# Encoder block on 8 cores: residual transposed by DMA, head 2 with separate sums

## The edit

It has three parts. (1) TensorE's transposes and ScalarE's copies of x1 are gone; SyncE issues eight DMA transposes per half, one of 128 tokens (512 KB of bf16) after each cast, from SBUF to SBUF, and the up-projection of tile t waits for the four of its tile. (2) Head 2 uses the extra matmuls on the diagonal blocks alone; its other blocks take the penalty from the exponential's bias and a factor per query at the emptying of the sums, so that each tile has three sets of sums ("all" for the diagonal, "lo", "hi"). The evacuation code, unchanged, treats "all" with plain copies and "lo" and "hi" with eight multiply-adds each. (3) SyncE's first loads (tables, lambdas, gain, gate bias) wait until the second quarter of the first x tile has landed.

```diff
--- before.py
+++ after.py
@@ -32,7 +32,9 @@
 B_RAMP, B_ROWS, B_BEHIND, B_SLOPE, B_END = 0, 1024, 1408, 1664, 2752
 
 
+
 FLAT = 3
+STEEP = 2
 
 HEADS = (7, 6, 5, 4, 3, 2, 1, 0)
 N_E = 10
@@ -74,6 +76,9 @@
             else:
                 all_of = made["diag"] + made["lo"] + made["hi"]
                 order = {"all": [(x, x["q"]) for x in all_of]}
+                if h >= STEEP:
+                    order = {"all" if cat == "diag" else cat: [(x, x["q"]) for x in made[cat]]
+                             for cat in ("diag", "lo", "hi")}
                 steps += all_of
             for cat, parts in order.items():
                 if not parts:
@@ -404,7 +409,7 @@
         ld_lnG, ld_lnB, stored = sem("ld_lnG"), sem("ld_lnB"), [sem("stored%d" % i) for i in range(2)]
         agg_done, var_done, root_done = sem("agg_done"), sem("var_done"), sem("root_done")
         dve_step, vn_done, mixed, merge_done = sem("dve_step"), sem("vn_done"), sem("mixed"), sem("merge_done")
-        squared = sem("squared")
+        squared, turned = sem("squared"), [sem("turned%d" % i) for i in range(2)]
         ln1_gain, ln1_done, ln2_gain, ln2_done, cast_done = (
             sem("ln1_gain"), sem("ln1_done"), sem("ln2_gain"), sem("ln2_done"), sem("cast_done"))
 
@@ -542,7 +547,7 @@
                         for x in steps:
                             x["begun"] = x["begun"] or x["pos"] == s["pos"]
                     apart, own = s["kb"] - 4 * s["t"], s["cat"] == "diag"
-                    ramp = s["h"] < FLAT
+                    ramp = s["h"] < STEEP or (own and s["h"] < FLAT)
                     for c in range(2):
                         mm = h.matmul(out=scoreb[e % 2][:, c, 0:128 * (q1 - q0)],
                                       lhsT=kt[c * 64:(c + 1) * 64, s["kb"] * 128:(s["kb"] + 1) * 128],
@@ -681,17 +686,6 @@
                         mm = h.matmul(out=bank[bk][:, gi * 128:(gi + 1) * 128], lhsT=vn[:, b, g_ * 128:(g_ + 1) * 128],
                                       rhs=WsT[:, g_, :], start=True, stop=True)
                     mm.then_inc(grouped, 1)
-
-                def transposes(k, t):
-                    for b in range(4):
-                        for half in range(2):
-                            bk = open_bank(("x1t", k, t, b, half), "act")
-                            h.wait_ge(cast_done, 8 * k + 4 * t + b + 1)
-                            for c in range(8):
-                                tr = h.transpose(out=bank16[bk][:, c * 128:(c + 1) * 128],
-                                                 in_=x1b[:, t, b, (8 * half + c) * 128:(8 * half + c + 1) * 128],
-                                                 identity=ident)
-                            tr.then_inc(grouped, 1)
 
 
                 mixes = {2: [(0, 0)], 3: [(1, 0)], 4: [(2, 0)], 5: [(3, 0)], 6: [(4, 0)], 7: [(5, 0)],
@@ -767,14 +761,12 @@
                             tall(lambda b: ("o", k, t, ct, b), "dve", merged_block, range(4), two)
                             slot_end[two[0][0]] = first + 1
                             slot_end[two[1][0]] = plan.n
-                            if t == 1 and ct == 2:
-                                transposes(k, 0)
                     for qd in range(4):
                         up = []
 
                         def up_group(i, fi, t):
-                            if qd == 0 and i in (0, 6) and fi == 0:
-                                h.wait_ge(freed["act"], plan.of["x1t", k, t, 3, 1][2])
+                            if qd == 0 and i == 0 and fi == 0:
+                                h.wait_ge(turned[t], 64 * (k + 1))
                             wv = up[i][1].rearrange("p (c n) -> p c n", c=16)
                             square_no[k, qd, 2 * i + fi, t] = len(square_no) + 1
                             wide(("up", k, qd, 2 * i + fi, t), "act", wv[:, :, fi * 128:(fi + 1) * 128], xC[:, t, :, :], 16)
@@ -785,7 +777,6 @@
                             for fi in range(2):
                                 up_group(i, fi, 0)
                         if early:
-                            transposes(k, 1)
                             for i in range(early):
                                 for fi in range(2):
                                     up_group(i, fi, 1)
@@ -934,6 +925,8 @@
 
             @block.sync
             def _(h):
+
+                h.wait_ge(ld_xq[0][1], 16)
                 h.dma_start(out=tabs, in_=tabs_d).then_inc(ld_tabs, 16)
                 h.dma_start(out=lamt.rearrange("p a b -> p (a b)"),
                             in_=lam4.rearrange("a b -> (a b)").partition_broadcast(128)).then_inc(ld_lam, 16)
@@ -968,6 +961,12 @@
                     h.dma_start(out=lnG, in_=ln1_g[0, :].partition_broadcast(128)).then_inc(ld_lnG, 16)
                     h.wait_ge(grouped, plan.of["sg", k, 15, 1][0])
                     h.dma_start(out=at(128 * K, [4, 2048], F32), in_=x_v[:, 8 * k + 4:8 * k + 8, :]).then_inc(ld_x32[1], 16)
+
+                    for t in range(2):
+                        for b in range(4):
+                            h.wait_ge(cast_done, 8 * k + 4 * t + b + 1)
+                            h.dma_start_transpose(out=xC[:, t, :, b * 128:(b + 1) * 128],
+                                                  in_=x1b[:, t, b, :]).then_inc(turned[t], 16)
                     h.wait_ge(ln1_gain, 8 * (k + 1))
                     h.dma_start(out=lnG, in_=ln2_g[0, :].partition_broadcast(128)).then_inc(ld_lnG, 16)
                     h.wait_ge(ln1_done, 8 * (k + 1))
@@ -1084,15 +1083,6 @@
                             h.wait_ge(grouped, plan.of["o", k, 0, 3, 3][0])
                         h.activation(out=x1b[:, t, b, :], in_=x32[4 * t + b], func=AF.Copy).then_inc(cast_done, 1)
 
-                    def copy_x1(t):
-                        for b in range(4):
-                            for half in range(2):
-                                done, bk, _ = plan.of["x1t", k, t, b, half]
-                                h.wait_ge(grouped, done)
-                                h.activation(out=xC[:, t, 8 * half:8 * half + 8, b * 128:(b + 1) * 128],
-                                             in_=bank16[bk].rearrange("p (a b) -> p a b", a=8),
-                                             func=AF.Copy).then_inc(freed["act"], 1)
-
                     def relu(qd, f, t):
                         done, bk, _ = plan.of["up", k, qd, f, t]
                         n = square_no[k, qd, f, t] - 1
@@ -1104,7 +1094,6 @@
                     deviations(0, 4)
                     for b in range(4):
                         cast(0, b)
-                    copy_x1(0)
                     relu(0, 0, 0)
                     relu(0, 1, 0)
                     deviations(4, 8)
@@ -1112,7 +1101,6 @@
                         cast(1, b)
                         for f in fs:
                             relu(0, f, 0)
-                    copy_x1(1)
                     for qd in range(4):
                         if qd == 0:
                             for f in range(12):
@@ -1447,18 +1435,18 @@
     tabs = np.zeros((128, T_END), dtype=np.float64)
     for h in range(NH):
 
-        before, after = 511, 0
+        before, after = (511, 0) if h >= FLAT else (0, 511)
         for apart in range(-12, 4):
-            if h < FLAT:
+            if h < STEEP:
                 tabs[:, T_LO + (apart + 12) * 8 + h] = SLOPES[h] * 128 * min(apart, 0)
-            else:
+            elif h >= FLAT or apart < 0:
                 tabs[:, T_LO + (apart + 12) * 8 + h] = (SLOPES[h] * (128 * apart + p - before))[:, 0]
         for apart in range(1, 32):
-            if h < FLAT:
+            if h < STEEP:
                 tabs[:, T_HI + (apart - 1) * 8 + h] = -SLOPES[h] * 128 * max(apart - 4, 0)
-            else:
+            elif h >= FLAT or apart >= 4:
                 tabs[:, T_HI + (apart - 1) * 8 + h] = (-SLOPES[h] * (128 * apart + p - after))[:, 0]
-        for qb in range(4 if h >= FLAT else 0):
+        for qb in range(4 if h >= STEEP else 0):
             tabs[:, T_QLO + qb * 8 + h] = (-SLOPES[h] * (128 * qb + p - before))[:, 0]
             tabs[:, T_QHI + qb * 8 + h] = (SLOPES[h] * (128 * qb + p - after))[:, 0]
     return tabs.astype(np.float32)
```

## The program it belongs to

```python
# D 2048, SEQ 4096, 8 heads, two softmax maps each, d_ff 8192
proj = x @ w_in
q, k = two maps of 64 per head; v: 128 per head
s = einsum(q, k) * 64**-0.5
w = softmax(s - slope_h*|t-s|)[map 0] - lam * softmax(...)[map 1]   # slope_h = 2**-(h+1)
attn = rms_norm(w @ v) * sub_gain * (1 - lambda_init)
sg   = u * (W_s @ layer_norm(gelu(v_sg)) + b_s)                     # in chunks of 128 tokens
merged = sigmoid(gate0) * (attn @ w_branch_attn) + sigmoid(gate1) * (sg @ w_branch_sg)
x1  = layer_norm(ALPHA * x + merged @ w_o)
out = layer_norm(ALPHA * x1 + square(relu(x1 @ w_up)) @ w_down)
```

## Baseline

| | |
|---|---|
| median of the runs | 4113.9 us |
| the profiled execution, its own time | 4113.03 us |
| its span on the slowest core | 4111.5 us |
| TensorE busy | 4039.8 us (98%) |
| VectorE / ScalarE busy | 1211.2 us (29%) / 1152.5 us (28%) |
| software DMA queue, share of 16 engines | 42.5% |
| granted TensorE clock, mean | 0.997 |
| share of the chain: up, gate, u (L659) / down, output, v (L671) | 40% / 30% |
| issue of one 128x512 matmul in the chain (55.25 us for 256) | 216 ns |
| head 2 | about 1001 to 1113 us |
| first half's transposes | 1730 to 1734 and 1789 to 1793 us |

### One profiled run, no edit

One profiled execution on the slowest core, in us unless ns is written; L12 is line 12 of the kernel. 1 busy time (PEld: TensorE's weight loads), 2 busy tenths in 40 slices (PEclk: granted clock), 3 DMA queues, 4 the chain that ended last, 5 costly groups with the idle time before them and its releaser, 6 DMA issues.

```text
span 4111.5 us, 66940 instructions; the slowest of 8 cores (4106.3 to 4111.5 us)
## 1 busy us (share of the span) xinstructions
PE 4039.8 (98%) x26870; PEld 2083.3 (51%) x26870; DVE 1211.2 (29%) x2087; ACT 1152.5 (28%) x1426; POOL 181.9 (4%) x348
## 2 busy tenths in 40 slices
PE   7999999999999999999999999999999999999998
PEld 4666666666654444444444444444444444444443
DVE  0123223233345222532112122562125312121227
ACT  0377778887652111120100001021110300001010
POOL 1000000000000000000000000000000000000000
PEclk9999999999999999999999999999999999999999
DMA  9614426031166444953434436584449543434342
GB/s 158 96 29 77 67 40 101 6 62 30 33 113 128 77 78 77 194 109 72 80 75 76 78 73 106 118 195 88 82 72 180 110 90 72 81 74 81 74 82 82
DMA packets 63528, 361.21 MB, mean 88 GB/s; under 512 B 6912, under 2 KB 11392, under 8 KB 28928
## 3 DMA queue, kind: packets, MB, share of 16 engines
q0 software_dynamic: 49536, 303.01, 42.5%
q1 hardware_dynamic: 13696, 53.92, 4.3%
HBM read 638.92 MB, written 20.97 MB: 160 GB/s over the span
## 4 chain that ended last, share of the span: by engine, by line
PE 96%; DVE 1%; issue 1%; ACT 1%; DMA 1%; POOL 0%; DVEq 0%; ACTq 0%; POOLq 0%
PE ps L659 40%; PE ps L671 30%; PE ps L584 8%; PE ps L507 8%; PE ps L504 5%; PE ps L547 5%; DMA sb_arena<-w_qkv 1%; PE ps L556 0%; ACT sb_arena L1005 0%; PE ps L691 0%; PE ps L566 0%; DVE sb_arena L1179 0%; ACT sb_arena L1092 0%; PE ps L600 0%; DVE sb_arena L1300 0%
## 5 line engine op out<-in xcount | busy, mean ns | idle before, releaser
L659 PE MATMUL ps<-sb_arena 128*128 128x512 bf16 x7680 | 1668.9, 380 | 12.4 <-ACT sb_arena L1092 9.5
L671 PE MATMUL ps<-sb_arena 128*128 128x512 bf16 x5632 | 1217.9, 379 | 0.0
L659 PEld LDWEIGHTS ps<-sb_arena 128*128 128x128 bf16 x7680 | 751.3, 98 | 917.5 <-issue 20.7
L671 PEld LDWEIGHTS ps<-sb_arena 128*128 128x128 bf16 x5632 | 551.0, 98 | 664.0
L1005 ACT ACTIVATE sb_arena<-ps,sb_arena 128x1024 bf16<-128x1024 f32 (+3 forms) x770 | 731.5, 1006 | 205.0 <-PE ps L547 145.2
L1102 ACT ACTIVATE sb_arena<-ps 128x512 f32<-128x512 f32 x256 | 152.0, 596 | 1379.5 <-PE ps L659 1379.5
L584 PE MATMUL ps<-sb_arena 128*128 128x129 bf16 x5774 | 394.8, 220 | 5.8 <-DVE sb_arena L1179 5.1
L584 PEld LDWEIGHTS ps<-sb_arena 128*128 128x128 bf16 x5774 | 338.6, 98 | 84.0 <-issue 58.2
L1324 DVE TENSOR_TENSOR sb_arena<-sb_arena 128x512 bf16<-128x512 f32 x256 | 176.4, 692 | 683.0 <-ACT sb_arena L1102 683.0
L507 PE MATMUL ps<-sb_arena 128*128 128x512 bf16 (+1 forms) x1408 | 347.0, 382 | 28.0 <-DMA sb_arena<-xt 22.5
L1336 DVE TENSOR_TENSOR sb_arena<-sb_arena,ps 128x512 f32<-128x512 f32 x192 | 131.8, 686 | 449.3 <-PE ps L671 449.3
(11 more groups left out here) (76 smaller groups left out, 1163.6 us busy)
## 6 DMA issues: line engine op xcount, KB each, us to landing
sb_arena<-w_up POOLq DMA_DIRECT2D x64, 1024.0 KB, 8.8
sb_arena<-w_dn POOLq DMA_DIRECT2D x64, 1024.0 KB, 8.8
sb_arena<-xt POOLq DMA_DIRECT2D x88, 512.0 KB, 13.2
sb_arena<-w_gate POOLq DMA_DIRECT2D x32, 1024.0 KB, 11.2
sb_arena<-w_o POOLq DMA_DIRECT2D x32, 1024.0 KB, 23.9
sb_arena<-w_br POOLq DMA_DIRECT2D x16, 1024.0 KB, 9.6
sb_arena<-x_own SPq DMA_DIRECT2D x4, 4096.0 KB, 38.1
out<-sb_arena SPq DMA_DIRECT2D x16, 1024.0 KB, 4.5
```

Source lines behind the costliest of these rows:

```text
L659: mm = h.matmul(out=bank[bk], lhsT=w[:, c, :], rhs=x[:, c, :], start=(c == 0), stop=(c == n_c - 1))
L671: mm = h.matmul(out=bank[banks[b]], lhsT=source(8 * k + c, b), rhs=wv[:, c, :], start=(k == 0 and c == 0), stop=(k == 1 and c == 7))
```

## A guess before measuring

The prediction took TensorE, busy 98% of the span, as the bound. Its terms gave 4113.9 - 23.8 + 4 - 6 = 4088 us, stated as 4091 because the transposes' rate was not in the trace; range 4078 to 4118.

## On the chip

Change in run time: +0.88%.

| | before | after |
|---|---|---|
| median of the runs | 4113.9 us | 4167.9 us |
| the profiled execution | 4113.03 us | 4144.86 us |
| span on the slowest core | 4111.5 us | 4143.3 us |
| ratio after / before | | 1.0088, 95% interval 1.0062 to 1.0113 |

The change made the kernel slower by about 0.9%. The ratio leaves out executions in which some cores ran at a lower clock, and the median in the table does not; the profiled execution is an undisturbed one.

The account below looks back on a forecast made before the run.

Parts of the forecast that it names:

- tile 0 in time: Up-projection of each half: tile 0's DMA transposes have 28 us, at 3 us per 512 KB, perhaps twice that beside weights.
- all waits: New waits of TensorE for the DMA transposes: 2 us per half, 4 us in all.
- The strongest rival: Up-projections: transposes several times slower beside a full weight stream, waits over 18 us per half, 4125 us; no own chance given.
- Tile 1 near its limit: Tile 1's up-projection: its last cast ends at 1779.90, columns wanted at about 1785.7, 6 us later.
- 23.8 us removed: Turning the residual on TensorE: 3.57 us plus 8.33 us with the wait for ScalarE's copies, in each of two halves.
- Head 2: Attention's head 2: 9 us of ramp matmuls saved, 3 us back for VectorE draining seven more sets of sums, net 6 us.
- Tables later: Start of the kernel: the first 70 us stay bound by the same bytes, so 0 us gained.

## Review

### Why the prediction was wrong

**The main cause.** The forecast was 4091 us, measured were 4144.9 us. The DMA transposes of tile 0 are issued while a backlog of weight loads fills the DMA engines, and they get through only when it has drained. The first 512 KB took 65.6 us to land, against 4.3 us for the same transfer in tile 1. The up-projection, which needs all four, was held back 30.1 us in the first half and 32.2 us in the second: 62.3 us, more than all that was saved. With the loads of w_up held back until the four had landed, the kernel took 4091.1 us and the wait for tile 0 was gone; with only the fifth and later loads held, 4106.1 us and a wait of 11.4 us; with none held, 4144.9 us and 30.1 us.

**The step that failed: tile 0 in time.** The prediction gave tile 0's transposes 28 us, expected them in time, and put 4 us into its sum for all waits; measured were 62.3. It read the full DMA engines (share 1.02, 172 GB/s) and turned that rate into 3 us for 512 KB, perhaps twice that. But where the engines are already full, 172 GB/s is what the others move, and a newcomer gets only its share. The packets show how small that was. The hardware queue grew from 13696 to 46976 packets, 2080 for each of the 16 transposes, about 252 B each, or 130 on each of 16 DMA engines if they are spread evenly. Between 1720 and 1730 of the changed kernel, 240 packets of a transpose went through and 240 of weights: one for one, but 0.06 MB against 1.70 MB. At 97.2% of 16 engines' 10 us a weight packet occupies an engine for 0.65 us, so 130 turns would take about 84 us (an estimate from these counts). The stream of weights ended before that, at 1760.7, and only then did the rest get through: between 1758 and 1761 the hardware queue moved 1,092 packets, more than in the 45 us before them. The page "DMA: Bandwidth & Descriptors" of the Trainium skill says, in its section "Queues, rings and completion order", that each DMA engine takes turns between the queues that have work, one whole packet at a time; this trace agrees with 240 packets against 240.

The kernel before shows the same turns, with a plain load of x on the hardware queue beside the weights (1660 to 1670, core 0):

```profile
q0 software_dynamic: 146, 1.06, 62.4%
q1 hardware_dynamic: 145, 1.19, 38.8%
```

There the packets are large on both sides, so equal turns gave equal bytes. It is the size of its packets that left the transpose 0.06 of 1.76 MB.

**The issue itself blocks.** The prediction counted only transfer time. In the busy stretch the issuing instruction held SyncE's sequencer for 44.2 us, then 21.1 us, until 1761.2; in quiet ones 1.3 to 2.9 us. So the third and fourth transposes could not even queue up before the weights had landed. What this adds to the slow packets, no run separates.

**The strongest rival was the right one, and priced too low.** The prediction named it: DMA transposes move several times slower than plain transfers beside a full weight stream, the up-projections wait over 18 us per half, and the kernel takes 4125 us. That is the mechanism. But 0.06 MB against 1.70 MB is nearly thirty times slower, the waits were 30.1 and 32.2 us, and the 4144.9 us lie above the range, which ended at 4118 us.

**Tile 1 near its limit: no wait at all.** The prediction saw 6 us for the transposes of tile 1. They landed 4.2 to 4.3 us after issue: GpSimd issues no load between 1739 and 1819, since the ring is full. With TensorE turning tile 0 and DMA turning tile 1, the kernel took 4085.8 us, and 4086.8 us in one more run, against about 4113 us before. On core 0 it was 28.1 us shorter than the kernel in which TensorE turns both tiles: 21.6 us of these stand in the two halves, and 4.7 are chance, as they stood already at the first scores of attention. The page "Advanced Engine Details and Errata" of the Trainium skill says in its section "X-Bar Transpose (TRN2)" that transposing DMAs are as fast as plain ones and expects 350 to 400 GB/s. Here a quiet transpose took 4.2 us from issue to landing, 125 GB/s with the latency in it, several in a row reached 278 GB/s at most (1762 to 1763), and one beside the weights 6 GB/s; the measurement decides.

**23.8 us removed: right on what was seen, short on the clock.** The prediction took 3.57 us per half for TensorE's first 64 transposes and 8.33 us for the second 64 with the wait for ScalarE's copies. These were read correctly, but behind that wait TensorE also ran at a lower granted clock. In the kernel with all transposes put back the clock was 0.91 from 1780 to 1800, and the first 49 matmuls took 12.42 us instead of 10.74. The trace of the kernel before had shown it: behind the wait 320 matmuls took 71.48 us, and at 216 ns each they are 69.1. Taking tile 1's transposes from TensorE saved 10.1 and 11.5 us in the two halves. In the changed kernel the clock worked the other way: during the 30 us wait it fell to half, and the work behind the wait paid about 1.8 us for it (from the first half's first up-projection to the end of the second half's output projection 1443.6 us, against 1441.8 us with tile 0 turned by TensorE, its transposes left out).

**Head 2: right within the head.** Forecast were 9 us of extra matmuls saved, less 3 us of waits for the emptying of the sums; head 2 took 103.7 us instead of 109.9. TensorE waited 1.6 us there for VectorE's multiply-adds, and VectorE had room for the 56 more. At the end of attention 3.5 us of it were left on core 0 (1178.3 against 1181.8 us).

**Tables later: no effect that stands out.** The first matmul came earlier (12.8 instead of 16.4 us on core 0), but the first scores stood at 167.7 instead of 168.4 us there, and at 172.6 instead of 170.2 on core 4. In the other kernels with this part they stood between 165.8 and 173.2 us on these two cores, so the early gain is lost in the scatter; the forecast was 0. Head 2 and the tables together, with the transposes undone, gave 4110.5 us, ratio 0.9972 with an interval from 0.9944 to 1.0001.

**The sum on core 0.** Waits +62.3, clock behind them about +4, transposes and copies -23.8, clock regained in tile 1 about -4, attention's end 3.5 us earlier: +35. Measured: 4107.6 to 4143.3, +35.7 us. The two terms for the clock are estimates from the first half, taken twice: 1.8 us behind the long wait, 1.7 to 2.4 us behind the wait for the copies. In the prediction's sum only the waits were far off: 4 us instead of 62.3.

**Open.** Whether a plain DMA of packets as small as 250 B would starve in the same way was not tried, though plain packets take the same turns; nor was what exactly fills up while the issue is blocked.

### What to carry to other kernels

Price a new DMA by what it gets beside the streams already running at that moment, not by the engines' rate. Where the DMA share read 1.0 here, each small packet waited for a large one, so the number of packets decided, and not the bytes. Before moving work from a busy engine to DMA, mark the latest time at which it must land and the time at which the prefetch stream pauses; here tile 1 (pause before the deadline) gained about 11 us per half and tile 0 (pause 22 us after the deadline) lost 30. Holding a prefetch whose data isn't needed yet can be the cheaper half of the trade: it turned 4144.9 us into 4091.1 us, though the ratio to the kernel before (0.9950) has an interval that reaches 1.0001.

### What the runs showed of the hardware

- A DMA transpose of 512 KB from SBUF to SBUF: 4.2 us from issue to landing in a quiet stretch, 65.6 us beside full weight loads; 2080 packets of about 252 B.
- Two queues with work take turns by the packet: 240 packets of about 250 B against 240 of about 7.1 KB in 10 us (0.06 and 1.70 MB), and 145 against 146 where both are large (1.19 and 1.06 MB).
- The issue of such a transpose holds the issuing sequencer: 1.3 to 2.9 us in quiet stretches, up to 44.2 us in a full one. All later work of that sequencer waits.
- A pause of 5 us of TensorE (the wait for the copies, all transposes put back) cost time beyond itself through the granted clock: 1.7 us over the next 49 matmuls. In the 30 us pause the granted clock fell to its lower level, 1.2 GHz, as five-microsecond stretches show (stretch, busy us (x) by engine, PEclk, DMA share, GB/s), and was still there when the matmuls began again:

```profile
1745.00:1750.00 5.00, 0.00 (x0) 0.00 (x0) 0.00 (x0) 0.00 (x0) 0.00 (x0) 0.50 1.02 173
...
1765.00:1770.00 5.00, 1.67 (x5) 0.59 (x6) 0.00 (x0) 0.00 (x0) 0.00 (x0) 0.50 0.57 109
```
